# Second FF stage of a hybrid decoder layer: seven block products in place of eight, outputs in two halves, weight sums on GpSimd

**Trace summary.** One profiled execution on the slowest core, in us unless ns is written; L12 is line 12 of the kernel. 1 busy time (PEld: TensorE's weight loads), 2 busy tenths in 40 slices (PEclk: granted clock), 3 DMA queues, 4 the chain that ended last, 5 costly groups with the idle time before them and its releaser, 6 DMA issues.

```text
span 745.8 us, 11968 instructions
## 1 busy us (share of the span) xinstructions
PE 738.1 (99%) x4398; PEld 642.8 (86%) x4398; DVE 523.5 (70%) x999; ACT 416.9 (56%) x777; POOL 178.8 (24%) x192
## 2 busy tenths in 40 slices
PE   9999999999999999999999999999999999999998
PEld 9998977877997878777888999999998888888886
DVE  5478888779986877757768988888887444435343
ACT  7768377756778886654366565565565323232230
POOL 3110346424555544300022323222230000000000
PEclk9999999999999999999999999999999999999999
DMA  9622222101111021112532333343333232333322
GB/s 332 250 80 57 68 87 69 46 29 58 58 58 58 29 76 39 57 46 96 198 111 88 96 104 113 114 114 91 107 89 112 86 112 85 103 95 91 108 84 113
DMA packets 21833, 70.95 MB, mean 95 GB/s; under 512 B 2448, under 2 KB 3600, under 8 KB 21520
## 3 DMA queue, kind: packets, MB, share of 16 engines
q1 hardware_dynamic: 21776, 70.19, 29.8%
HBM read 68.08 MB, written 2.10 MB: 94 GB/s over the span
## 4 chain that ended last, share of the span: by engine, by line
PE 84%; DVE 7%; ACT 5%; issue 2%; DMA 1%; POOL 0%; SPq 0%; DVEq 0%; POOLq 0%
PE psum L1830 23%; PE psum L1832 23%; PE psum L1831 23%; PE psum L1838 5%; PE psum L2027 4%; PE psum L2004 2%; PE psum L2005 2%; DVE w_lo L1311 1%; DMA x2T<-in_xT 1%; ACT w_hi L929 1%; DVE x2T L1812 1%; ACT h L929 1%; ACT q_st L929 1%; DVE prob L1525 1%; DVE x2T L1678 1%
## 5 line engine op out<-in xcount | busy, mean ns | idle before, releaser
L929 ACT ACTIVATE w_hi<-stage 128x512 fp32r<-128x512 f32 (+4 forms) x149 | 118.4, 802 | 113.0 <-DMA stage<-in_panels 106.7
L1311 DVE TENSOR_TENSOR w_lo<-stage,w_hi 128x1024 fp32r<-128x1024 f32 (+4 forms) x74 | 76.4, 1037 | 110.4 <-ACT w_hi L929 106.4
L1830 PE MATMUL psum<-hT_hi,w_hi 128*128 128x256 f32 (+1 forms) x324 | 113.5, 350 | 0.8 <-DVE q_st L1467 0.6
L1831 PE MATMUL psum<-hT_lo,w_hi 128*128 128x256 f32 (+1 forms) x324 | 107.3, 331 | 0.0
L1830 PE MATMUL psum<-a_hi,w_hi 128*128 128x512 f32 x256 | 99.7, 389 | 0.2 <-issue 0.2
L1831 PE MATMUL psum<-a_lo,w_hi 128*128 128x512 f32 x256 | 99.6, 389 | 0.0
L1832 PE MATMUL psum<-a_hi,w_lo 128*128 128x512 f32 x256 | 99.6, 389 | 0.0
L1832 PE MATMUL psum<-hT_hi,w_lo 128*128 128x512 f32 (+1 forms) x264 | 90.6, 343 | 0.0
L1116 ACT ACTIVATE prob<-prob,neg_max 128x128 f32<-128x128 f32 (+3 forms) x96 | 53.8, 560 | 35.3 <-DVE neg_max L1525 34.6
L893 POOL TENSOR_TENSOR w_lo<-stage,w_hi 128x512 fp32r<-128x512 f32 x46 | 59.6, 1299 | 36.2 <-ACT w_hi L929 36.1
L1830 PE MATMUL psum<-t_hi,w_hi 128*128 128x256 f32 x240 | 67.9, 283 | 0.0
(11 more groups left out here) (276 smaller groups left out, 1708.4 us busy)
## 6 DMA issues: line engine op xcount, KB each, us to landing
stage<-in_panels SPq DMA_DIRECT2D x104, 512.0 KB, 3.6
xT_in<-in_xT SPq DMA_DIRECT2D x8, 260.0 KB, 5.0
x_in<-in_x SPq DMA_DIRECT2D x4, 512.0 KB, 7.2
phi<-in_phi SPq DMA_DIRECT2D x2, 1024.0 KB, 6.4
x2T<-in_xT SPq DMA_DIRECT2D x1, 2048.0 KB, 8.8
out_xT<-x2T SPq DMA_DIRECT2D x8, 256.0 KB, 2.0
stage<-in_panels SPq DMA_DIRECT2D x8, 212.0 KB, 5.1
stage<-in_panels SPq DMA_DIRECT2D x4, 408.0 KB, 3.1
```

What stands on the lines that cost most here:

```text
L929: return nc.scalar.activation(dst, src, ACT.Copy, scale=scale)
L1311: tt_op(w_lo[:, p % SLOTS, cols], stage[:, p % SLOTS, cols], hi_place(p)[:, cols].bitcast(F32), ALU.subtract)\
L1830: mm(dst, a_h, b_h, start=start, stop=False)
L1831: mm(dst, a_h, b_l, start=False, stop=False)
```

**Timings so far.**

| what | value |
|---|---|
| time, median of 3 runs | 747.87 us (747.30 to 748.69) |
| span of the profiled execution | 745.8 us |
| TensorE busy | 738.1 us (99%) |
| VectorE busy | 523.5 us (70%) |
| ScalarE busy | 416.9 us (56%) |
| GpSimd busy | 178.8 us (24%) |
| chain that ended last | TensorE 84%, VectorE 7%, ScalarE 5% |
| granted TensorE clock | full in all slices |

**Reference program.**

```python
# S = 512 tokens, D_MODEL = 1024, D_FF = 4096
x = x + merged @ w_out[l]
h2 = rms_norm(x, g_mlp[l])
x = x + jnp.square(jax.nn.relu(h2 @ w_ff1[l])) @ w_ff2[l]
```

**Change tried.** The second FF stage is done by seven block products too. The 4096 inner features are taken as eight quads of 512 and the 1024 outputs as two halves of 512. A step is one quad for one half: 84 matmuls with 256 moving columns, that add to seven PSUM banks. There are 16 steps in four passes; a pass keeps its seven banks open, and at its end they are added to the residual.

- For each step GpSimd makes all four weight sums. In the 15 pairs of the first FF stage it makes two, as before.
- For each pair of activation tiles GpSimd scales the tiles (VectorE did) and makes four sums of blocks (`sum_forms`); ScalarE rounds and VectorE makes the low parts (`low_forms`). The scaling of 14 of the 16 pairs and the sums of three of them are issued during the first FF stage.
- In three of four passes GpSimd adds the shared term to the residual (`add_u`).
- The stores of the output follow the passes. The panels of `w_ff2` are cut as four blocks of rows by 256 columns; their number and size stay.

```diff
+PASSES = (0, range(0, 2)), (1, range(0, 5)), (0, range(2, 8)), (1, range(5, 8))
+STEPS = [(r, half, quad) for r, (half, quads) in enumerate(PASSES) for quad in quads]
+FORM_SLOTS = 3
+EARLY_FORMS = {0: [2], 3: [5], 4: [7], 5: [9], 9: [11], 10: [13], 11: [15]}
+LATE_FORMS = {0: [3], 1: [4], 3: [6], 4: [8], 8: [10], 9: [12], 10: [14]}
+FIRST_FORMS = {12: [0], 13: [1]}
+SCALED_AT = {5: [0, 1], 6: [2, 3], 7: [4, 5], 8: [6, 7], 9: [8], 10: [9], 11: [10], 12: [11], 13: [12], 14: [13],
+             15: [14], 16: [15]}
...
-    panels += [("w_ff2", i, 1, 0, D) for i in range(FF // P)]
+    for _, half, quad in STEPS:
+        panels += [("w_ff2", 4 * quad, 4, half * 4 * P + m * 2 * P, 2 * P) for m in range(2)]
...
+            def sum_s34(n):
...
+                if n > PAIRS:
+                    nc.gpsimd.tensor_tensor(s_sum[n % 2][:, 0, :], a21, a22, ALU.add).then_inc(s12_done, 1)
+                    pool.wait_ge(s12_done, 2 * n + 1)
+                    nc.gpsimd.tensor_tensor(s_sum[n % 2][:, 1, :], s_sum[n % 2][:, 0, :], a11, ALU.subtract)\
+                        .then_inc(s12_done, 1)
                 nc.gpsimd.tensor_tensor(s_sum[n % 2][:, 2, :], a11, a21, ALU.subtract).then_inc(s34_done, 1)
                 pool.wait_ge(s12_done, 2 * n + 2)
                 nc.gpsimd.tensor_tensor(s_sum[n % 2][:, 3, :], a12, s_sum[n % 2][:, 1, :], ALU.subtract)\
                     .then_inc(s34_done, 1)
...
+            def scale_act(i):
...
+                a = act[:, 2 * i:2 * i + 2, :]
+                nc.gpsimd.tensor_tensor(a, a, rstd_bc[:, None, :].to_broadcast([P, 2, S]), ALU.mult)\
+                    .then_inc(act_scaled, 1)
+
+            def sum_forms(i):
...
+                t, flat = form_sum[form_slot(i)], act[:, 2 * i:2 * i + 2, :]
+                link(nc.gpsimd.tensor_tensor(t[:, 0::2, :], flat[:, :, half_s:],
+                                             flat[:, 0, :].rearrange("p (a t) -> p a t", a=2), ALU.subtract))
+                link(nc.gpsimd.tensor_tensor(t[:, 1, :], flat[:, 1, half_s:], t[:, 0, :], ALU.subtract))
+                nc.gpsimd.tensor_tensor(t[:, 3, :], flat[:, 1, 0:half_s], t[:, 1, :], ALU.subtract)\
+                    .then_inc(forms_summed, 1)
+
+            def add_u(r):
...
+                nc.gpsimd.tensor_tensor(x, x, pass_u[:, :, :].rearrange("p a (d t) -> p a d t", d=2), ALU.add)\
+                    .then_inc(u_added, 1)
+                x = quadrant(r, 1, slice(0, half_s))
+                nc.gpsimd.tensor_tensor(x, x, pass_u[:, 1, :].rearrange("p (d t) -> p d t", d=2), ALU.add)\
+                    .then_inc(u_added, 1)
+
+            sum_s34(0)
+            for n in range(NSTEPS):
+                m = n - PAIRS
+                for i in LATE_FORMS.get(m, []):
+                    sum_forms(i)
+                if n + 1 < NSTEPS:
+                    sum_s34(n + 1)
+                for i in SCALED_AT.get(n, []):
+                    scale_act(i)
+                for i in FIRST_FORMS.get(n + 1, []) + EARLY_FORMS.get(m + 1, []):
+                    sum_forms(i)
+                if m >= 0 and closes[m] and n + 1 < NSTEPS:
+                    add_u(STEPS[m][0])
...
+            def low_forms(i):
...
+                tt_op(b11_lo, b11, hi[:, 0, :].bitcast(F32), ALU.subtract).then_inc(form_b_lo, 1)
+                tt_op(b2_lo, b2, hi[:, 1:3, :].bitcast(F32), ALU.subtract).then_inc(form_b_lo, 1)
+                ve.wait_ge(form_t_hi, i + 1)
+                tt_op(form_lo_t[form_slot(i)], form_sum[form_slot(i)],
+                      form_t[form_slot(i)].bitcast(F32), ALU.subtract).then_inc(form_t_lo, 1)
...
+            for m, (r, _, _) in enumerate(STEPS):
+                n = PAIRS + m
+                low_last(n)
+                if m and closes[m - 1]:
+                    add_lasts(STEPS[m - 1][0])
+                for i in EARLY_FORMS.get(m, []):
+                    low_forms(i)
+                if n + 1 < NSTEPS:
+                    low_first(n + 1)
+                if closes[m]:
+                    add_firsts(r)
+                for i in LATE_FORMS.get(m, []):
+                    low_forms(i)
+                if n + 1 < NSTEPS:
+                    low_s(n + 1, 0)
+                    low_s(n + 1, 1)
...
-            for q in range(NFF):
...
-                for b in Y_ORDER:
...
-                    last = product(dst, hi_place(FF2 + q)[:, cols], w_lo[:, slot, cols], a_hi[:, q % SLOTS, :],
-                                   a_lo[:, q, :], start=q == 0, stop=q == NFF - 1)
+            for m, (r, _, quad) in enumerate(STEPS):
...
+                for k in range(7):
+                    if k == 0:
+                        te.wait_ge(form_lo, 4 * n + 1)
+                        te.wait_ge(form_b_lo, 2 * (2 * quad + 2))
+                    elif k == 2:
+                        te.wait_ge(form_lo, 4 * n + 2)
+                        te.wait_ge(form_t_lo, 2 * quad + 2)
+                    elif k == 3:
+                        te.wait_ge(form_lo, 4 * n + 3)
...
+                    turns = [(i, d) for i in range(2) for d in range(2)]
...
+                        last = product(dst[:, d * half_s:(d + 1) * half_s], high[:, cols], lows[k][:, cols], b_hi, b_lo,
```

More of the change, by code:

```diff
@@ L316, in hybrid_layer @@
     assert FF1 % SLOTS == 0 and FF2 % SLOTS == 0 and PLAIN == 2 and PAIRS % 2
-    Y_ORDER = [4, 5, 6, 7, 0, 1, 2, 3]
+    NSTEPS = PAIRS + len(STEPS)
+    opens = [m == 0 or STEPS[m - 1][0] != STEPS[m][0] for m in range(len(STEPS))]
+    closes = opens[1:] + [True]
+    left_open = [sum(not closes[i] for i in range(m + 1)) for m in range(len(STEPS))]
+    final_use = {quad: m for m, (_, _, quad) in enumerate(STEPS)}
     bank = Banks()
@@ L369, in hybrid_layer @@
             bank.use(("pair", n, i), n % 2 * 4 + i)
-    for b in range(8):
-        bank.use(("y", b), b)
+    for r in range(len(PASSES)):
+        for k in range(7):
+            bank.use(("y", r, k), (4 + k - r) % 8)
+    LAST = len(PASSES) - 1
+    bank.use("y_last", (4 + 7 - LAST) % 8)
     rounded = ["ki"] + INDEX_HALVES + ["ksT", "ksT", "kaT"]
@@ L396, in hybrid_layer @@
         released[OUT0 + i] = ("full", ("out", i))
[L397 to L403, removed]
+    for f in range(PLAIN):
+        released[FF1 + f] = ("full", ("ff1", f))
+    for n in range(NSTEPS):
+        released[FF1 + PLAIN + 2 * n] = ("product", (n, 1))
+        released[FF1 + PLAIN + 2 * n + 1] = ("product", (n, 6))
     with ExitStack() as ctx:
@@ L563, in hybrid_layer @@
         ss_st = place("ss_st", [P, 2, S], Z + 40 * K, F32R)
-        assert base + Z + 126 * K <= nc.sbuf_usable_end
+        half_s = S // 2
+        more = Z + 126 * K
+        form_m = place("form_m", [P, 6, 4, half_s], Z + 72 * K)
+        form_r = place("form_r", [P, 6, 4, half_s], Z + 72 * K, F32R)
+        form_e = place("form_e", [P, 15, half_s], more)
+        form_x = place("form_x", [P, 15, half_s], more, F32R)
+        form_b = [form_x[:, 0:3, :], hT_hi[:, 0:6:2, half_s:], hT_hi[:, 0:3, 0:half_s], hT_lo[:, 0:3, 0:half_s],
+                  form_r[:, 4, 1:4, :], hT_hi[:, 1:6:2, half_s:]]
+        form_t = [form_x[:, 3:7, :], hT_lo[:, 0::2, half_s:], hT_hi[:, 4:8, 0:half_s], hT_lo[:, 4:8, 0:half_s],
+                  form_r[:, 0:4, 0, :], hT_lo[:, 1::2, half_s:]]
+        form_sum, form_lo_t = [[e[:, 7:11, :], e[:, 11:15, :], f[:, 0:4, 1, :], f[:, 0:4, 2, :], f[:, 0:4, 3, :],
+                                f[:, 5, :, :]] for e, f in ((form_e, form_m), (form_x, form_r))]
+        pass_u = place("pass_u", [P, 2, S], Z - 4 * K)
+        assert base + more + 15 * K <= nc.sbuf_usable_end
         bank_full = [sem(f"bank_full{b}") for b in range(8)]
@@ L631, in hybrid_layer @@
         pair_relu = sem("pair_relu")
-        act_done = sem("act_done")
         ss_hi_done = sem("ss_hi_done")
         ss_lo_done = sem("ss_lo_done")
-        a_hi_done = sem("a_hi_done")
-        a_lo_done = sem("a_lo_done")
-        y_done = sem("y_done")
+        norm2_done = sem("norm2_done")
+        act_scaled = sem("act_scaled")
+        forms_summed = sem("forms_summed")
+        form_b_hi = sem("form_b_hi")
+        form_b_lo = sem("form_b_lo")
+        form_t_hi = sem("form_t_hi")
+        form_t_lo = sem("form_t_lo")
+        product_used = {k: sem(f"product_used{k}") for k in (1, 4, 5, 6)}
+        first_taken = sem("first_taken")
+        u_added = sem("u_added")
         dve_chain = sem("dve_chain")
@@ L666, in wait_released, with wait_product, wait_form_free, form_slot @@
                 eng.wait_ge(panel_used, what)
+            elif kind == "product":
+                wait_product(eng, *what)
             else:
                 wait_full(eng, what)
+        def wait_product(eng, n, k):
+            if n >= PAIRS and closes[n - PAIRS]:
+                wait_full(eng, ("y", STEPS[n - PAIRS][0], k))
+            elif n >= PAIRS:
+                eng.wait_ge(product_used[k], left_open[n - PAIRS])
+            elif k == 5:
+                eng.wait_ge(s4_used, n + 1)
+            else:
```

(220 more changed lines are left out.)

39 lines of the change are left out of this document (20 added, 19 removed).

**Outcome.** The kernel now needs 12.5% more time.

| kernel | time, median | ratio to before, 95% interval |
|---|---|---|
| before | 747.59 us | 1 |
| after | 840.65 us (840.09 to 841.77, 4 runs) | 1.1245 [1.1229, 1.1261] |

The change makes the kernel 93 us slower. Parts of the page of the kernel after come first: engines' busy time, and rows of the span in 40 slices.

A forecast was written before the change was run, and what follows sets the result against it. It took the shared SBUF time of VectorE and GpSimd, which take turns, as the limit in place of TensorE. 748 us plus 56 (second stage) plus 20 (first stage) gave about 824 us, range 770 to 860.

The forecast's parts named there:

- TensorE's work falls by about 15 us, if nothing else limits: Second FF stage: sixteen steps of 9.98 us are 160 us of TensorE work, 15 us fewer, unless another limit appears.
- Both engines' SBUF times add up: Both FF stages: VectorE's two-SBUF-input operations and GpSimd's take turns; a step's sums and lows need 9.5 of 9.98 us.
- The second stage needs about 230 us, 56 us more: Second FF stage: sums, lows, scalings and residual additions of both engines total about 230 us against 174.
- In the first stage 35 us of excess, of which about 20 reach TensorE, as sums may run half a step late: First FF stage: scalings, form sums and lows add 49 us of shared time; 35 us exceed free time, about 20 delay TensorE.
- The half step (5 us) of slack: First FF stage: sums may run up to half a step late before TensorE waits, so only about 20 us reach it.
- The end hardly changes: After the last matmul: the last addition and store were forecast to stay nearly the same.
- The way to the other side, 733 us if the semaphore waits keep the engines apart: Whole kernel: turns cost little, buffers absorb the rest, TensorE sets the pace, 733 us; chance of any faster result 0.10.
- the discount that the first stage did not get: First FF stage: of 35 us of excess shared time, only about 20 us were counted as reaching TensorE.

**Why the prediction was right.**

The measured outcome, 840.65 us against 747.59, has one main cause. VectorE's operations with two SBUF inputs and GpSimd's operations that read SBUF take turns, and the change puts far more of both side by side than the stages have time for. With every GpSimd operation of the FF stages replaced by memsets of about the same duration, which read nothing, the kernel took 759.75 us (timed once): 81 of the 93 us are gone, and VectorE's 128x1024 low parts fall from 1.77 and 2.27 us to 1.22 us.

- **TensorE's work falls by about 15 us, if nothing else limits.** Confirmed in the main: with GpSimd only writing and two of the four weight sums on VectorE the second stage took 164.5 us at full clock, 161.6 of them busy, where 174.4 us were and 160 us were forecast. The whole took 738.51 us, 9 us under the kernel before.
- **Both engines' SBUF times add up.** That they take turns is confirmed. This was read from three neighbouring rows of the kernel before, where a 0.69 us VectorE operation took 1.66 us behind GpSimd. The Trainium skill, SBUF — State Buffer, Who interferes with whom, says the same of a VectorE instruction with two SBUF inputs and a GpSimd instruction that reads SBUF, and says that one that only writes does not contend. By that rule the write-only run had to free VectorE, and the trace agrees: 1.22 us beside memsets.
- **The second stage needs about 230 us, 56 us more.** It took 232 us, 58 us more. The size is right, but the reason is not complete, and that it comes within 2 us is partly luck. The sum took the shared time for the only limit, yet with no turns at all (GpSimd only writing) the stage still took 186 us and not 160. A chain is hidden there: panels land, GpSimd makes four sums one after another, VectorE's first low part writes over the panel and must wait for the last of them, and TensorE starts the next step on it. With that one wait cut the same kernel took 741.95 us, 18 us less. So of the 72 us above 160, 46 go with the turns and 26 stay without them, of which the cut wait gives back 17. The prediction had this chain nowhere.
- **In the first stage 35 us of excess, of which about 20 reach TensorE, as sums may run half a step late.** This step failed. All 35 us reached it: the 15 pairs took 184.8 us where 149.7 us were. With the scaling alone made write-only they took 155.5 us, with all GpSimd work made write-only 149.8 us. The half step (5 us) of slack was not there. In the kernel before, the low part that opens a pair was ready only 0.05 to 0.8 us before TensorE began the pair, in the four pairs that begin between 446 and 478 us, since it waits for the pair's last GpSimd sum. The first scaling then delays it beyond that. Rows of the pair at which the scaling begins, first in the kernel before (VectorE's low part, TensorE's first matmul of the pair), then in the kernel after, with later pair starts (start us, duration us, engine, what, idle before):

```profile
...
475.78 1.23 DVE L1718 TENSOR_TENSOR w_lo<-stage,w_hi 128x1024 fp32r<-128x1024 f32 x1 [0.63 <-POOL s_sum L921]
...
477.06 0.39 PE L1830 MATMUL psum<-hT_hi,w_hi 128*128 128x256 f32 x1
...
```

```profile
...
475.73 5.73 POOL L1022 TENSOR_TENSOR act<-act,rstd_bc 128x1024 f32<-128x1024 f32 x2
475.82 3.40 DVE L1870 TENSOR_TENSOR w_lo<-stage,w_hi 128x1024 fp32r<-128x1024 f32 x1 [0.63 <-POOL s_sum L1014]
...
479.27 0.39 PE L2041 MATMUL psum<-hT_hi,w_hi 128*128 128x256 f32 x1 [1.97 <-DVE w_lo L1870]
...
493.43 0.39 PE L2041 MATMUL psum<-hT_hi,w_hi 128*128 128x256 f32 x1 [2.33 <-DVE w_lo L1870]
...
535.90 0.39 PE L2041 MATMUL psum<-hT_hi,w_hi 128*128 128x256 f32 x1 [2.59 <-DVE w_lo L1870]
...
548.48 0.58 PE L2041 MATMUL psum<-hT_hi,w_hi 128*128 128x256 f32 x1 [2.23 <-DVE w_lo L1870]
...
```

Beside a scaling the low part takes 3.40 us and not 1.23, and TensorE waits 1.97 us for it. From then on pairs with two scalings begin 14.2 us apart (479.27 to 493.43) and pairs with one 12.6 us (535.90 to 548.48), in place of 10: 4.2 and 2.6 us more. The prediction's excess of shared time gives 3.8 and 1.2 us for them (5.2 and 2.6 us of scaling less 1.4 us free). So its total of 35 us is the measured one, but pair by pair it is not, and the free time was not there for the single scalings. From 456 to 573 us the profile's chain of the work that ended last runs through VectorE, ScalarE and GpSimd and holds no matmul.

- **The end hardly changes.** Confirmed: 3.5 us behind the last matmul, 3.2 before.
- **The way to the other side, 733 us if the semaphore waits keep the engines apart.** It did not happen. With GpSimd only writing and two weight sums on VectorE, so without turns and with a shorter chain, the kernel took 738.51 us, 5.5 us from that price.

The predicted 824 us is 17 us under the measured time, and 15 of them are the discount that the first stage did not get.

A smaller GpSimd share alone does not cure it. With two of the four weight sums of each step given back to VectorE the kernel took 826.29 us, 14 us less. The estimate was 20 us: 39 us leave GpSimd's side of the shared time and 19 us come into VectorE's.

One term is in no step of the prediction. In the stretches where TensorE stalls its granted clock is below full (0.94 over the first stage, 0.89 over the second), and its matmuls are busy for 184.6 us in the second stage, against 161.6 us with GpSimd only writing and two sums on VectorE; in the first stage it is 160.8 against 149.4 us. Most of these 34 us run beside VectorE's and GpSimd's work. On the chain of the work that ended last, matmuls at 0.21 us each in place of 0.12 stand for some 14 us of both stages; at full clock they would take 8. So an estimate from the profile's chain is that about 6 of the 93 us are the clock's. No run kept the clock up while the turns stayed, so this share is not shown by experiment.

**What to carry to other kernels.**

Before work is moved to GpSimd, add its time to that of VectorE's two-input SBUF operations in the same stretch, and compare the sum, not each engine's busy share, with the time that the stretch has. Then read how long before its use the last input of a step is ready. That, and not the number of buffers, is the slack: here it was under 1 us, and all of the excess reached TensorE. Follow the chain from one step to the next, too. Serial operations on a slow engine ahead of an in-place write can set the pace while every engine still looks idle for part of the time.

**What the runs showed of the hardware.**

- GpSimd's memsets did not slow VectorE: with GpSimd only writing, VectorE's 128x1024 low parts took 1219 ns on average (1218 in the kernel before), with GpSimd busy for 203 us of the two stages. It is reading that brings the turns, not being busy.
- A stall costs more than itself. In the kernel after TensorE was idle for 7.1 us until 646.47 us, and then ran at half its rate. Windows of 5 us of the kernel after: length, busy us (and number of instructions) of TensorE, its weight loads, VectorE, ScalarE and GpSimd, then granted clock, DMA share, GB/s:

```profile
...
640.00:645.00 5.00, 0.00 (x0) 0.00 (x0) 5.00 (x3) 0.49 (x1) 5.00 (x3) 0.89 0.35 105
645.00:650.00 5.00, 3.54 (x16) 3.54 (x17) 5.00 (x3) 0.00 (x0) 4.92 (x4) 0.50 0.00 0
650.00:655.00 5.00, 5.00 (x41) 5.00 (x40) 4.83 (x6) 1.69 (x2) 4.84 (x4) 0.93 0.00 0
655.00:660.00 5.00, 5.00 (x44) 5.00 (x43) 5.00 (x5) 4.09 (x7) 4.84 (x4) 1.00 0.47 125
...
```

From 645 to 650 us the granted clock is 0.50 of 2.4 GHz, the 1.2 GHz level, with 16 matmuls in 3.5 us; from 655 us on it is full, with 44 in 5 us. The Trainium skill, TensorE: Matmul & The Clock Gate, What's actually happening, describes these same two levels, the lower one for an engine that has been idle, and says that this is not frequency scaling. The rows here show the fall behind the idle stretch.
